# Turning the normalised FFN blocks with transposing DMAs in place of TensorE transposes

**Profiler page.** How to read it: one execution, slowest core, us unless ns; L and a number is a source line. 1 busy time by engine, 2 the same in 40 slices (tenths; PEclk the granted TensorE clock), 3 DMA queues, 4 the chain that set the end, 5 groups by cost and what they waited for, 6 DMA issues and landing times.

```text
span 898.0 us, 13479 instructions; the slowest of 8 cores (889.6 to 898.0 us)
## 1 busy us (share of the span) xinstructions
PE 852.6 (95%) x4724; PEld 427.3 (48%) x4804; DVE 388.8 (43%) x562; ACT 310.9 (35%) x643; POOL 124.5 (14%) x258
## 2 busy tenths in 40 slices
PE   4899999989899999999869999999999999999996
PEld 2654676645344445444434444444444444444442
DVE  2556449564567777774323122231232322212122
ACT  2564412361556676566123111331123321111111
POOL 2431002000222322231020010000000000000000
PEclk9999999999999999999989999999999999999998
DMA  8894049964950233219899113010130101200011
GB/s 177 198 227 137 2 73 163 175 108 108 233 126 26 94 118 95 95 48 191 155 228 193 31 71 140 25 47 1 71 138 26 48 1 53 97 40 0 1 47 71
DMA packets 21716, 87.12 MB, mean 97 GB/s; under 512 B 2929, under 2 KB 2929, under 8 KB 20498
## 3 DMA queue, kind: packets, MB, share of 16 engines
q0 software_dynamic: 6912, 33.92, 23.6%
q1 hardware_dynamic: 14738, 52.34, 17.1%
HBM read 103.38 MB, written 16.78 MB: 134 GB/s over the span
## 4 chain that ended last, share of the span: by engine, by line
PE 80%; DMA 6%; issue 4%; DVE 4%; ACT 4%; POOL 1%; SPq 0%; DVEq 0%; ACTq 0%; POOLq 0%
PE pp L407 77%; PE pp L417 3%; DMA xa<-x 3%; DMA wing<-w_ing 2%; DVE xc L1067 1%; DMA x<-xc 1%; ACT pb L919 1%; ACT jk L869 1%; ACT jk L876 1%; DVE zc L1070 0%; SPq L1534 0%; DMA grow_s<-grow 0%; ACT jk L899 0%; DVE tm L1070 0%; DVE pT L1217 0%
## 5 line engine op out<-in xcount | busy, mean ns | idle before, releaser
L407 PE MATMUL pp<-h3a,wgu 128*128 128x512 bf16 x687 | 155.1, 384 | 1.2 <-issue 0.4
L407 PE MATMUL pp<-h3b,wgu 128*128 128x512 bf16 x689 | 151.8, 379 | 0.8
L1070 DVE TENSOR_TENSOR actb<-pp,sg 128x512 bf16<-128x512 f32 x88 | 60.8, 691 | 209.6 <-PE pp L407 205.6
L1070 DVE TENSOR_TENSOR tm<-pp,G 128x512 f32<-128x512 f32 x96 | 65.1, 689 | 126.5 <-PE pp L407 111.4
L930 ACT ACTIVATE sg<-pp 128x512 f32<-128x512 f32 x88 | 52.4, 597 | 193.6 <-PE pp L407 193.5
L869 ACT ACTIVATE jk<-pp 128x512 bf16<-128x512 f32 x96 | 57.7, 601 | 163.9 <-PE pp L407 153.6
L407 PE MATMUL pp<-wda,actb 128*128 128x512 bf16 x505 | 112.7, 379 | 0.4
L407 PEld LDWEIGHTS pp<-h3a,wgu 128*128 128x128 bf16 x704 | 69.4, 99 | 82.9 <-issue 4.3
L407 PEld LDWEIGHTS pp<-h3b,wgu 128*128 128x128 bf16 x704 | 68.7, 98 | 82.1
L407 PEld LDWEIGHTS pp<-wda,actb 128*128 128x128 bf16 x512 | 50.1, 98 | 60.4
L1397 POOL TENSOR_SCALAR st<-st 128x1 f32<-128x1 f32 x48 | 19.9, 414 | 366.0 <-ACT jk L869 365.9
(11 more groups left out here) (134 smaller groups left out, 874.7 us busy)
## 6 DMA issues: line engine op xcount, KB each, us to landing
xd<-x SPq DMA_DIRECT2D x28, 512.0 KB, 5.6
wgu<-w_gu POOLq DMA_DIRECT2D x22, 512.0 KB, 13.0
xc<-x SPq DMA_DIRECT2D x16, 512.0 KB, 5.2
x<-xc SPq DMA_DIRECT2D x16, 512.0 KB, 4.4
out<-xd SPq DMA_DIRECT2D x16, 512.0 KB, 2.7
xa<-x SPq DMA_DIRECT2D x9, 512.0 KB, 13.6
wda<-w_dn POOLq DMA_DIRECT2D x4, 1024.0 KB, 25.5
xb<-x SPq DMA_DIRECT2D x7, 512.0 KB, 24.9
```

What stands on the lines that cost most here:

```text
L407: return e.matmul(out, lhsT=lhsT, rhs=rhs, start=k == 0, stop=k == n - 1)
L1070: return e.tensor_tensor(out=out, in0=in0, in1=in1, op=op)
```

**Timings so far.**

- three runs: 901.33, 903.13, 969.3 us; median 903.13
- profiled execution: 899.56 us, span of its slowest core 898.0 us
- spans of the eight cores: 889.6 to 898.0 us
- TensorE busy: 852.6 us, 95% of the span
- VectorE, ScalarE, GpSimd busy: 388.8 (43%), 310.9 (35%), 124.5 us (14%)
- DMA moved: 87.12 MB; ordinary queue 17.1%, software queue 23.6% of the 16 engines' span
- chain that ended last: TensorE 80%, DMA 6%, VectorE 4%, ScalarE 4%, GpSimd 1%, issue 4%

**Task.**

```python
x = x + rmsnorm(parallel_conv_mixer(rmsnorm(x, mix_pre_g), ...), mix_post_g)
x = x + rmsnorm(memory_cross_attention(rmsnorm(x, xa_pre_g), mem_n, ...), xa_post_g)
x = x + rmsnorm(swiglu_ffn(rmsnorm(x, ffn_pre_g), w_gate, w_up, w_down), ffn_post_g)

def swiglu_ffn(h, w_gate, w_up, w_down):      # D = 1024, hidden 2816
    g = jnp.einsum("bsd,df->bsf", h, w_gate)
    u = jnp.einsum("bsd,df->bsf", h, w_up)
    return jnp.einsum("bsf,fd->bsd", jax.nn.silu(g) * u, w_down)
```

**Modification.** For the second to fourth tile, the eight TensorE transposes and the ScalarE copy of a block are gone. SyncE issues one transposing DMA for each block, from `hst[b % 2]` straight into `h3`. The first gate/up unit of such a tile waits for the tile's four DMAs on two semaphores, one for each `hst` buffer; ScalarE's square and VectorE's normalised block wait for the DMA that last read their buffer. SyncE issues the DMA when the block is there, when block 31's residual add is done (the memory of `h3b` was in use until then) and, from the third tile on, when the tile that last read that half of `h3` has finished its gate/up units.

```diff
--- before.py
+++ after.py
@@ -225,6 +225,7 @@
         s_x = [sem("s_x%d" % s) for s in range(11)]
         l_id, l_gr, l_sm, l_sm2, l_sel, l_wsm, l_cb = (sem(n) for n in (
             "l_id", "l_gr", "l_sm", "l_sm2", "l_sel", "l_wsm", "l_cb"))
+        s_ft = [sem("s_ft%d" % i) for i in range(2)]
         l_gm, l_g1, l_g2, l_g3, l_g4 = (sem(n) for n in ("l_gm", "l_g1", "l_g2", "l_g3", "l_g4"))
 
         p_g0, p_tx, p_glu, p_hs, p_cv, p_zt, p_conv, p_b, p_nt, p_out = (sem(n) for n in (
@@ -313,7 +314,6 @@
                 TO.append(("p", i - 3))
             if i in TFB:
                 TO.append(("f", TFB[i]))
-        TO += [("f", B) for B in range(4, NB)]
         TBANK = {n: i % 2 for i, n in enumerate(TO)}
 
         ATT = []
@@ -383,7 +383,7 @@
         GDN = order([("p", n) for i in range(NB + 4) for n in ([16 + i - 4] if i >= 4 else []) + ([i] if i < NB else [])]
                     + [("p", 32 + n) for n in range(NB)])
         POUT = order([n for n in PO if n[0] == "p"])
-        T3I = order([("f", B) for B in range(NB)])
+        T3I = order([("f", B) for B in range(4)])
 
 
         def pe_program(e):
@@ -588,12 +588,15 @@
 
             def t3(B):
                 q.wait_ge(d_h3, B + 1)
-                src = hf if B < 4 else hst[B % 2]
-                t8(("f", B), lambda kc: src[:, kc * 128:(kc + 1) * 128], 128, (a_t3, T3I[("f", B)])).then_inc(p_t3, 1)
+                t8(("f", B), lambda kc: hf[:, kc * 128:(kc + 1) * 128], 128, (a_t3, T3I[("f", B)])).then_inc(p_t3, 1)
 
             def gu_unit(t, j):
                 p = pair(("gu", t, j))
-                q.wait_ge(a_t3, 4 * t + 4)
+                if t:
+                    q.wait_ge(s_ft[0], 32 * t)
+                    q.wait_ge(s_ft[1], 32 * t)
+                else:
+                    q.wait_ge(a_t3, 4)
                 q.wait_ge(l_gu[j], 16)
                 for v in range(2):
                     free(p, v)
@@ -764,8 +767,6 @@
             for t in range(NF):
                 for j in range(nf if t == 0 else 0, NJ):
                     gu_unit(t, j)
-                    if t + 1 < NF and j in (8, 11, 14, 17):
-                        t3(4 * t + 4 + (j - 8) // 3)
                 for b in range(4):
                     down(t, b)
             assert count[0] == len(PO) and tcount[0] == len(TO)
@@ -894,7 +895,8 @@
                 else:
                     q.wait_ge(*loaded(("f", B)))
                     q.wait_ge(p_ta, NB)
-                    q.wait_ge(p_t3, B - 1)
+                    if B >= 6:
+                        q.wait_ge(s_ft[B % 2], 16 * ((B - 4) // 2))
                     x, out = xtile(("f", B)), hst[B % 2][:, :]
                 e.activation(out=out, in_=x, func=AF.Square, scale=1.0 / 32.0,
                              accum_out=rst(("f", B))[0]).then_inc(a_sqf, 1)
@@ -905,8 +907,6 @@
                 if t == 0:
                     q.wait_ge(p_sc, NEAR)
                     q.wait_ge(p_tp, NEAR)
-                if t == 1:
-                    q.wait_ge(d_x, GDN[("p", 31)])
                 e.activation(out=h3[t % 2][:, :, b * 128:(b + 1) * 128], in_=tbv(TBANK[("f", B)]).rearrange(
                     "p (k n) -> p k n", n=128), func=AF.Copy).then_inc(a_t3, 1)
 
@@ -1054,8 +1054,6 @@
                     silu(t, j)
                     if t + 1 < NF and j in (6, 9, 12, 15):
                         sqf(4 * t + 4 + (j - 6) // 3)
-                    if t + 1 < NF and j in (8, 11, 14, 17):
-                        t3c(4 * t + 4 + (j - 8) // 3)
                 for b in range(4):
                     post_sq(32 + 4 * t + b)
 
@@ -1610,6 +1610,11 @@
                     B = 4 * t + b
                     if t + 1 < NF:
                         q.wait_ge(d_h3, B + 5)
+                        q.wait_ge(d_x, GDN[("p", 31)])
+                        if t:
+                            q.wait_ge(p_gu, 2 * NJ * t)
+                        e.dma_start_transpose(out=h3[(t + 1) % 2][:, :, b * 128:(b + 1) * 128],
+                                              in_=hst[b % 2][:, :]).then_inc(s_ft[b % 2], 16)
                     else:
                         q.wait_ge(*stored(("out", B - 4)))
                     load(("o", B), x2_d[B])
```

**Outcome.** The kernel now needs 1.1% more time.

| | before | changed |
|---|---|---|
| runs of the comparison, median | 902.23 us | 911.24 us (911.18 to 912.38) |
| ratio, 95% interval | | 1.0109 [1.0088, 1.0129] |
| spans of the eight cores, profiled execution | 889.6 to 898.0 us | 902.5 to 909.6 us |
| mean granted TensorE clock of a core | 0.988 to 0.995 | 0.980 to 0.984 |

The kernel became 1.1% slower. Some runs, whatever the kernel, are slower because the cores of one die show a lower clock (969.3 us before): the medians in microseconds count them, the ratios leave them out.

A forecast was written before the change was run, and what follows sets the result against it. The prediction took TensorE to bound the four FFN tiles; 5.4 us from transposes plus about 4 from the first tile's wait, with nothing added for the DMAs, made about 9 us off 902: 893 us, range 886 to 910.

The forecast's parts named there:

- Twelve groups of eight transposes at 0.45 us, 5.4 us in all: On TensorE in the FFN tiles: the next matmul starts 0.45 us after a group begins, so removing twelve saves 5.4 us.
- TensorE's wait for block 4 in the first tile: First FFN tile: TensorE's 6.56 us idle behind a late load falls away, giving back 4 to 5 us, less on other cores.
- the next limit behind the wait: First FFN tile: VectorE's gate product of unit 7 would stop TensorE halfway through unit 10, losing about 1.8 us.
- The landing time of a transposing DMA beside the weights: First tile, DMA engines full of weights: a 256 KB transfer in small pieces may take 8 to 20 us and just fits.
- The room: Time for a DMA to land: 18 us until ScalarE's square rewrites the buffer, some 7 more from TensorE's spare PSUM pairs.
- The other side: DMAs over 30 us stall ScalarE; TensorE's PSUM runs out twice in three tiles, near 930 us; slower by over 2%: 0.17.

**Why the prediction was wrong.**

The prediction said 893 us, range 886 to 910: 9 us gained, and no price for the new DMAs. The kernel took 911.24 us for 902.23 before: 9 us lost.

**The cause.** In the first FFN tile the transposing DMA of block 4, the first of the twelve, took 34.6 us to land on the slowest core (34.6 to 43.0 us on the eight), since the DMA engines had the FFN's down weights in another queue and gave the two queues one packet in turn (100 for 101, 148 for 148). ScalarE's square two blocks later waited 26.2 us for the buffer that this DMA reads, and TensorE, out of PSUM, idled 16.7 us (16.7 to 21.9 us on the eight cores). With four buffers in place of two the DMA was as late (38.6 us) and the kernel took 892.3 us, 0.9893 of before. With two buffers again and the down weights issued only after the first two DMAs had landed, these took 4.6 and 3.9 us on the slowest core and the kernel 892.7 us.

**Twelve groups of eight transposes at 0.45 us, 5.4 us in all: right where it can be seen.** The eight groups made ready in the second and third tile gave 3.6 us (352.9 to 349.3 us from the second tile's first matmul to the end). With only these eight replaced by transposing DMAs the kernel took 0.9958 of before, 3.8 us less.

**TensorE's wait for block 4 in the first tile, which falls away, worth 4 to 5 us on the slowest core and less on others: right in mechanism, and seen only where no new wait takes its place.** Before, TensorE waited 0.3 to 6.6 us there by core. With four buffers the stretch from the remaining units of the first tile to the second tile took 97.0 us on the mean of the eight cores, for 102.9 before: 5.9 us less, of which 1.8 are four groups of transposes and 4.1 the wait and the low clock behind it. Between the slowest cores it was more than forecast: 96.7 for 107.5 us, 10.8 less, 9.0 without the transposes. I had left out the low clock: behind the wait of 6.56 us the next 47 recorded matmuls took 12.01 us, where the same number took 10.31 later. The price that I forecast for the next limit behind the wait, 1.8 us at a gate product, was 0.7 us on the slowest core of the changed kernel (2.4 us on another).

**The landing time of a transposing DMA beside the weights, 8 to 20 us, which "just fits" and so adds nothing to the sum: the step that failed.** It measured 34.6 to 43.0 us by core. I had scaled from a load of 512 KB that took 10 us there, by bytes with some room for small pieces. Bytes were the wrong measure. The data of such a load are 128 packets of 4 KB; the transposing DMA of 256 KB is 1056 packets, most of 256 bytes. While the other queue is full, each DMA engine does one packet of each in turn, 0.63 us a pair, and an engine has 66 of the 1056: 42 us if the weights had lasted. On the slowest core it was 34.6, because they ran out at about 496 us; on the core with 43.0, SyncE's own loads went ahead (0.98 MB in its queue in the first 12 us). A plain copy of the same bytes in 256-byte pieces landed after 44.8 us and gave 913.6 us, so it is not the turning. In 2048-byte pieces the copy still took 21.9 us, behind loads in its own queue, but the kernel only 897.8 us. Without bulk loads beside it, in the later tiles, the transposing DMA took 2.7 to 4.6 us.

**The room, 18 us for the buffer and some 7 for TensorE's spare PSUM pairs, 25 in all: about 5 us too much.** TensorE stopped 19.8 us after the DMA's issue (462.92 to 482.74); in this tile the blocks follow one another more closely, as the first was late. The DMA was 15 us over.

**The other side as I told it: the right mechanism, at the wrong extent.** I gave a DMA of over 30 us stalling TensorE twice in each of three tiles, 930 us. The stall came once, in the one tile where weights are loaded. How long the DMA engines stay full could be read from the kernel before: block 4 is ready at 458.0 us on core 4, and the DMA share there (430 to 560 us in 40 slices of 3.25 us) is nine tenths or more from 446 to 495 us, 37 us beyond that point.

```profile
DMA  9990799999999999999970000000720300300993
```

The forecast's 893 us with the 19.4 us that it lacked (16.7 idle, 0.7 at the product, about 2 at half clock) comes to 912 us.

**What to carry to other kernels.**

Price a DMA beside another full queue by packets, not bytes: count its packets for each DMA engine and those ahead of it in its own queue, and multiply by the time of one pair of packets, one of each queue (here 0.6 to 0.7 us with weights in packets of some 7 KB). A transfer of small pieces (here a transposing DMA or a copy in 256-byte pieces) was harmless in a calm stage, 2.7 to 4.6 us, and ten times as long beside bulk loads; either issue the bulk loads behind it, or give it so many buffers that nobody waits for it. Here two more buffers, in memory that was idle just then, turned +1.1% into -1.1%.

**What the runs showed of the hardware.**

- One transposing DMA of a 128x1024 bf16 block, SBUF to SBUF, is 1056 packets and lands in 2.7 to 4.6 us on the slowest core in the tiles without weight loads, about as fast as a plain copy of the same block in 256-byte pieces there (medians 3.4 and 2.7 us in the two tiles).
- Two queues with work shared the engines one packet for one, at 256 bytes against some 7 KB (100 for 101) and at 2 to 4 KB against some 6 KB (498 for 502).
- The issue of a transposing DMA held SyncE for 1.2 to 1.9 us in the later tiles, but for 26.9 to 33.4 us by core for the second one while the first was in flight beside the weights, and SyncE's loads behind it came as much later. With plain copies in 256-byte pieces it was the loads behind them that were held, 12.7 and 23.2 us on the slowest core, so this too goes with the small pieces and not with the turning. It cost nothing here: with four buffers SyncE was held 31.1 us and TensorE had no gap, as the load behind it was not wanted before the down blocks.
- After 16.7 us without a matmul TensorE's granted clock was 0.50 in the next 4 us and 1.00 from 504 us on: 10 matmuls in 4 us in place of 20.
